# A linear-attention stage on TensorE: the next head's query and key products, now transposed, move between the steps of this head's recurrence, with running-sum decays and stationary sample states

## The chip, the cores and the metric

The kernel runs on the 8 cores of one Trainium2 chip. Each core works on its own data, with no exchange between cores. A core has five engines with a queue each: PE (TensorE, matrix products), DVE (VectorE), ACT (ScalarE), POOL (GpSimd) and SP (SyncE). Here SP and POOL issue the DMAs, and POOL also does one small masking operation. The metric is device time in microseconds (us) of the slowest core.

## The reference

One inference step of one decoder layer, for a prompt group (4 sequences of 2048 rows) and a sample group (128 sequences of 4 new rows, each with a recurrent state of its own). The change is in the gated linear attention (GLA) branch. For each of 4 heads (256 key columns, 512 value columns):

```python
log_a = log_sigmoid(a_lr @ w_a2 + b_a) / 16          # one decay per row and key column
q = q * 256 ** -0.5
b = cumsum(log_a)                                    # inside a chunk of rows
q_dec, k_inv = q * exp(b), k * exp(-b)
k_tail = k * exp(b_last - b)
attn = tril(q_dec @ k_inv.T)
o = attn @ v + q_dec @ S                             # S is 256 x 512, one per sequence and head
S = exp(b_last)[:, None] * S + k_tail.T @ v
o = rmsnorm(o, g_gla_norm) * silu(g)
```

A convolution branch, a gated merge and an MLP follow. They are the same before and after.

## The kernel before

A core owns 1024 prompt rows (eight blocks of 128, `tb` 0 to 7), 64 sample rows (16 sequences of 4, block 8), and 16 x 4 sample states of 512 KB each in float32 (`sg_in` in, `sg_s` out). It also runs through 1024 earlier rows (`x_pre`) in a prefix stage that gives the prompt state `S_all` at its first row.

All engines run lists of instructions in program order, and semaphores tie them together. The stages are: prefix (`pe_prefix`, `act_prefix`, `dve_prefix`), GLA (`pe_gla`, `act_gla`, `dve_gla`), convolution, merge, MLP. A barrier ends each stage.

**Prefix.** SP loads the eight blocks of `x_pre` (`p_x`). POOL loads first `walr`, 16 columns of `w_in`, and then weights in pieces of 16 x 512 columns (`wslot`, 4 MB of float32 read, 2 MB of bf16 written). PE waits for the constants and for `walr` before anything else. Then it transposes four normalised blocks (L688), makes the low-rank decay input (`lowrank`), and starts the key products `pK` (16 products of 128x512 each).

**GLA.** First PE makes all query/key and value products of head 0 (`fill(288)`, L789, 16 products of 128x512 for each of 18 groups). Then each head h has two parts:

- `head_start(h)`: 12 groups of gate products (L810), with the decay work of blocks 8 and 0 between them.
- A loop over the eight blocks. Step `tb` makes the output `O` (three products), the state update `u` (two), and takes two sample sequences: `inter` (QmT stationary, the state S0b moving, 2 products of 512 columns) and `su` (two products). Between these stand nine pieces of four products each (`fill(nf)`) of the next head's query/key and value products. For the next block, the decays are made on the way by float32 products against triangular constants (L830, L831, L835), ACT's exponentials and DVE's scaling, then PE's transposes of q and k (L846).

A sample state takes this way: SP loads it into one of two buffers `S0`, ACT casts it to bf16 (`cast_s0`, L1303), PE makes `inter` and `su`, DVE updates it twice (L1696), SP stores it, waits until the store has landed, and loads the state two later into the same buffer:

```python
                e.wait_ge(*rdd.at(("su", h, s, 1)))
                e.dma_start(out=sg_s[s, h].rearrange("(dc p) v -> p dc v", p=128), in_=S0[s % 2]).then_inc(s0_st[s % 2].sem, 16)
                i = h * 16 + s + 2
                if i < 64:
                    e.wait_ge(*s0_st[s % 2].at((h, s)))
                    e.dma_start(out=S0[s % 2], in_=sg_in[i % 16, i // 16].rearrange("(dc p) v -> p dc v", p=128)).then_inc(s0_ld[s % 2].sem, 16)
```

The order of work on each engine is written out by hand, as nested loops over heads, blocks and places in a step.

Of the kernel before, what the change touches and what calls it, by code (L numbers as in the profile page):

```python
# [13 lines left out]
NT = 1088  # L14
# [14 lines left out]
BLOCK_AT = {2 + 4 * _b: _b for _b in range(9)}  # L29

# [49 lines left out]
def build_program():  # L80
# [19 lines left out]
    vec_t = din("vec_t", [128, 48])  # L100
# [48 lines left out]
    eps_t = at("eps_t", AC + 10784, (1,), F32)  # L149
    one_t = at("one_t", AC + 10816, (1,), F32)  # L150
    vecT = at("vecT", AC + 10848, (48,), F32)
# [31 lines left out]
    wslot += several("wslot2", R2, 2, (16, 512), BF16)  # L183
# [8 lines left out]
    qk, vv = [], []  # L192
    for i, (o_qk, o_vv) in enumerate(((R3 + 4352, R3 + 13568), (R3 + 21760, AC + 14112))):
        qk.append(at("qk%d" % i, o_qk, (9, 512), BF16))
        vv.append(at("vv%d" % i, o_vv, (8, 512), BF16))
    vS = several("vS", R3 + 30976, 2, (512,), BF16)
    gdec = several("gdec", R3 + 33024, 2, (32,), F32)
    o_ss = several("o_ss", R3 + 33280, 4, (4,), F32)
    ATS = at("ATS", R3 + 33408, (128,), BF16)
    qkTS = at("qkTS", R3 + 33664, (4, 128), BF16)  # L200
    ge1 = at("ge1", R4, (256,), F32)
    gnla = at("gnla", R4 + 1024, (256,), F32)
    gerb = at("gerb", R4 + 2048, (256,), F32)
    geb = at("geb", R4 + 3072, (256,), F32)
    genb = at("genb", R4 + 4096, (256,), F32)
    qd = several("qd", R4 + 5120, 2, (256,), BF16)
    ki = several("ki", R4 + 6144, 2, (256,), BF16)
    kt = several("kt", R4 + 7168, 2, (256,), BF16)
    qkT = several("qkT", R4 + 8192, 2, (4, 128), BF16)
    AT = several("AT", R4 + 10240, 2, (128,), BF16)  # L210
    on = several("on", R4 + 10752, 2, (512,), BF16)
    Sbf = several("Sbf", R4 + 12800, 2, (2, 512), BF16)
    QmT = at("QmT", R4 + 16896, (2, 16, 64), BF16)
    Ktm = several("Ktm", R4 + 20992, 2, (256,), BF16)
    S0 = several("S0_", R4 + 22016, 2, (2, 512), F32)
    S0b = several("S0b", R4 + 30208, 2, (2, 512), BF16)
    ktS = at("ktS", R5 + 16384, (256,), BF16)
    junk2 = at("junk2", R5 + 16896, (512,), BF16)
    decS = at("decS", R5 + 17920, (32,), F32)
# [65 lines left out]
    qm_ok = Tally(nc, "s_dve_qm")  # L285
    s0_ld = [Tally(nc, "s_ld_s0_%d" % i, 16) for i in range(2)]
    s0_st = [Tally(nc, "s_st_s0_%d" % i, 16) for i in range(2)]
# [29 lines left out]
    for h in range(4):  # L317
        loads.append((("wv", h), [(w_in_v[:, :, C_V + h * 512:C_V + (h + 1) * 512], 0, 512)]))
    for h in range(4):
        loads.append((("qk", h), [(w_in_v[:, :, C_Q + h * 256:C_Q + (h + 1) * 256], 0, 256),  # L320
                                  (w_in_v[:, :, C_K + h * 256:C_K + (h + 1) * 256], 256, 256)]))
        loads.append((("v", h), [(w_in_v[:, :, C_V + h * 512:C_V + (h + 1) * 512], 0, 512)]))
        loads.append((("g", h), [(w_in_v[:, :, C_G + h * 512:C_G + (h + 1) * 512], 0, 512)]))
# [19 lines left out]
    for i, (key, parts) in enumerate(loads):  # L343
        slot_of[key] = {("qk", 0): 2, ("v", 0): 3}.get(key, i % 2)
        for _ in parts:
            ld_w[slot_of[key]].plan(key)
# [54 lines left out]
    for i in range(3):  # L401
        ring(("malr", i), rdd)

    pn = [0]

# [5 lines left out]
    def qk_out(tb):  # L411
        return pja if tb % 2 else pjd

    def v_out(tb):
        return pjd if tb % 2 else pja

    def plan_proj(h):
        for tb in range(9):
            proj_bank(("qk", h, tb), qk_out(tb))
        for tb in range(9):  # L420
            proj_bank(("v", h, tb), v_out(tb))

# [4 lines left out]
    plan_proj(0)  # L427
    for h in range(4):
        for c in range(4):
            for t in range(3):  # L430
                proj_bank(("g", h, c, t), pja)
        if h:
            plan_one(("onT", h - 1, 8), T0, rdd)
        plan_one(("z", h, 8), 0, rda)
        plan_one(("b", h, 8), 1, rda)
        plan_one(("dec", h, 8), 0, rda)
        plan_one(("z", h, 0), 0, rda)
        plan_one(("qkT", h, 8), T0, rdd)
        plan_one(("b", h, 0), 1, rda)
        plan_one(("dec", h, 0), 0, rda)  # L440
        plan_one(("A", h, 8), 0, rdd)
        plan_one(("qkT", h, 0), T0, rdd)
        B.put(("OS", h), OS, mm, on_ok)
        plan_one(("A", h, 0), 0, rdd)
        if h < 3:
            plan_proj(h + 1)
        for tb in range(8):
            if tb < 7:
                plan_one(("z", h, tb + 1), 0, rda)
            B.put(("O", h, tb), 3, mm, on_ok)  # L450
            on_ok.plan(("O", h, tb))
            plan_one(("u", h, tb, 0), 2, rdd)
            if tb < 7:
                plan_one(("b", h, tb + 1), 1, rda)
                plan_one(("dec", h, tb + 1), 0, rda)
# [4 lines left out]
            if tb < 7:  # L460
                plan_one(("qkT", h, tb + 1), T0, rdd)
# [1636 lines left out]
```

## Time and profile before

| | us |
|---|---|
| median of 3 runs (lowest, highest) | 3111.11 (3110.79, 3116.47) |
| the profiled execution | 3110.44 |
| its span on the slowest core, core 5 | 3108.6 |
| prefix, and head 0's products waiting for weights | 0 to 277.7 |
| head 0's query, key and value products | 277.7 to 340.3 |
| heads 0, 1, 2 | 340.3 to 854.5 |
| head 3, to the last update of a sample state | 854.5 to 1013.7 |
| first product of the convolution stage | 1032.8 |

The span runs from the first to the last instruction of a core; the execution's own time is 1.8 us longer. In rows of a timeline the columns are: start, duration, engine, source line, operation, output<-inputs, shape, count, and in brackets the idle time ahead of it and who ended it.

### The profile page before, as it was taken

What the parts mean: (1) busy time and instruction counts of PE and PEld (TensorE: products, weight loads), DVE (VectorE), ACT (ScalarE), POOL (GpSimd) and SP (SyncE); (2) the same over time, 40 slices, a digit from 0 to 9 for tenths busy, and PEclk for the clock granted to TensorE, in tenths of its full rate; (3) what the DMA queues carried; (4) which work ended last, traced back from release to release, by engine and by line L of the source; (5) the groups of instructions that cost most, each with busy time, mean ns of one, the idle gap of its engine ahead of it and who ended that gap; (6) DMA issues with size and microseconds to landing.
All of it is one profiled execution on the core that took longest, in us unless ns stands there. A gap on an engine that the chain in (4) does not pass through costs nothing.

```text
span 3108.6 us, 46241 instructions; the slowest of 8 cores (3077.2 to 3108.6 us)
## 1 busy us (share of the span) xinstructions
PE 2803.8 (90%) x17092; PEld 1323.9 (43%) x17092; DVE 1129.9 (36%) x1871; ACT 738.6 (24%) x1393; POOL 158.1 (5%) x159
## 2 busy tenths in 40 slices
PE   2899998989986799978899999869999999999995
PEld 1344443434332355534344444334444444444442
DVE  2442152433424122203310222143553643644637
ACT  2441344434353111115431000041001001010012
POOL 0000010111111000000000000000000000000000
PEclk8999999999976899999999999979999999999998
DMA  9159156564564577753333445533343534435353
GB/s 217 28 127 150 21 156 144 134 162 112 157 121 149 133 143 142 142 118 55 55 55 59 77 80 133 107 54 55 55 81 61 77 65 72 69 68 82 55 82 129
DMA packets 225719, 309.50 MB, mean 100 GB/s; under 512 B 10864, under 2 KB 170096, under 8 KB 220673
## 3 DMA queue, kind: packets, MB, share of 16 engines
q0 software_dynamic: 163248, 163.65, 35.5%
q1 hardware_dynamic: 62255, 142.91, 15.1%
q8 instruction: 143, 2.34, 0.3%
q14 instruction: 73, 0.60, 0.1%
HBM read 398.62 MB, written 48.74 MB: 144 GB/s over the span
## 4 chain that ended last, share of the span: by engine, by line
PE 80%; DMA 10%; ACT 4%; issue 3%; DVE 2%; SPq 1%; DVEq 0%; ACTq 0%; POOL 0%; POOLq 0%
PE bank L645 62%; PE tbank L789 3%; PE bank L789 3%; DMA sg_s<-S 3%; DMA S<-sg_in 3%; PE bank L810 2%; PE tbank L810 2%; PE bank L972 2%; DMA wslot<-w_out 2%; DMA walr<-w_in 1%; PE bankOS L876 1%; ACT S0b L1303 1%; DMA wslot<-w_in 1%; ACT f_junk L1096 1%; PE bank L1004 0%
## 5 line engine op out<-in xcount | busy, mean ns | idle before, releaser
L645 PE MATMUL bank<-wslot,fT 128*128 128x512 bf16 (+1 forms) x2304 | 501.3, 379 | 0.0
L645 PE MATMUL bank<-hfT,wslot 128*128 128x512 bf16 (+1 forms) x3072 | 474.7, 318 | 0.8 <-ACT hfT L1121 0.8
L645 PE MATMUL bank<-hT,wslot 128*128 128x512 bf16 (+1 forms) x2560 | 470.8, 345 | 2.5 <-SPq L1993 2.5
L1860 DVE TENSOR_TENSOR x<-bank,x 128x512 f32<-128x512 f32 (+1 forms) x576 | 397.0, 691 | 100.4 <-DVE x L1860 71.1
L645 PEld LDWEIGHTS bank<-wslot,fT 128*128 128x128 bf16 (+1 forms) x2304 | 226.1, 99 | 271.6 <-issue 10.1
L645 PEld LDWEIGHTS bank<-hfT,wslot 128*128 128x128 bf16 x3072 | 230.9, 98 | 246.6 <-issue 5.7
L645 PEld LDWEIGHTS bank<-hT,wslot 128*128 128x128 bf16 x2560 | 218.2, 99 | 243.6 <-issue 11.6
L1441 ACT ACTIVATE xs<-bank 128x512 f32<-128x512 f32 (+1 forms) x192 | 83.9, 471 | 828.5 <-PE bank L645 828.4
L1847 DVE SCALAR_TENSOR_TENSOR fT<-bank,xs 128x512 bf16<-128x512 f32 (+1 forms) x192 | 97.0, 533 | 382.5 <-ACT xs L1441 382.5
L789 PE MATMUL bank<-wslot,hT 128*128 128x512 bf16 (+1 forms) x576 | 147.9, 391 | 0.9 <-DMA wslot<-w_in 0.9
L789 PE MATMUL tbank<-wslot,hT 128*128 128x512 bf16 (+1 forms) x576 | 148.3, 393 | 0.0
L645 PE MATMUL bank<-wslot,mixT 128*128 128x512 bf16 (+1 forms) x576 | 127.4, 383 | 16.7 <-DMA wslot<-w_out 14.7
L1696 DVE SCALAR_TENSOR_TENSOR S<-S,decS,bank 128x512 f32<-128x512 f32 x128 | 94.8, 746 | 90.0 <-PE bank L645 85.9
L645 PE MATMUL bank<-oT,wslot 128*128 128x512 bf16 (+1 forms) x768 | 118.9, 317 | 0.5 <-ACT mixT L1389 0.5
L645 PE MATMUL bank<-cb,wslot 128*128 128x512 bf16 (+1 forms) x768 | 118.6, 317 | 0.0
L1883 POOL DMA_DIRECT2D wslot<-w_in x46 | 52.9, 1153 | 1119.1 <-PE bank L645 491.3
L876 PE MATMUL bankOS<-S0b,QmT 128*64 128x512 bf16 x128 | 46.6, 451 | 67.0 <-ACT S0b L1303 67.0
L645 PEld LDWEIGHTS bank<-wslot,mixT 128*128 128x128 bf16 (+1 forms) x576 | 57.0, 100 | 86.8 <-issue 22.6
L1823 DVE TENSOR_TENSOR m<-bank,sgb 128x512 f32<-128x512 f32 (+1 forms) x48 | 25.6, 534 | 183.1 <-PE bank L645 183.1
L1303 ACT ACTIVATE S0b<-S 128x1024 bf16<-128x1024 f32 x64 | 67.4, 1053 | 77.3 <-DMA S<-sg_in 72.5
L645 PEld LDWEIGHTS bank<-oT,wslot 128*128 128x128 bf16 x768 | 58.0, 98 | 61.1 <-issue 0.7
L645 PEld LDWEIGHTS bank<-cb,wslot 128*128 128x128 bf16 x768 | 57.8, 98 | 60.4
(217 smaller groups left out, 2566.0 us busy)
## 6 DMA issues: line engine op xcount, KB each, us to landing
wslot<-w_ff POOLq DMA_DIRECT2D x32, 2048.0 KB, 15.4
wslot<-w_in POOLq DMA_DIRECT2D x22, 2048.0 KB, 19.6
S<-sg_in SPq DMA_DIRECT2D x64, 512.0 KB, 4.1
sg_s<-S SPq DMA_DIRECT2D x64, 512.0 KB, 3.2
u<-ub SPq DMA_DIRECT2D x256, 100.0 KB, 6.1
wslot<-w_in POOLq DMA_DIRECT2D x24, 1024.0 KB, 16.4
p_x<-x_pre SPq DMA_DIRECT2D x8, 1024.0 KB, 21.9
m_x<-x_main SPq DMA_DIRECT2D x8, 1024.0 KB, 11.0
```

The source lines that it names most:

```text
L645: ins = e.matmul(out, lhsT=l, rhs=r, start=(i == 0), stop=(i == n - 1))
L789: ins = e.matmul(fbank[B.of[key]][0:T, :], lhsT=hT[:, kc, tb * 128:tb * 128 + T], rhs=ws[:, kc, :], start=(kc == 0), stop=(kc == 15))
L810: ins = e.matmul(fbank[B.of[key]][:, 0:n], lhsT=ws[:, kc, c * 128:(c + 1) * 128], rhs=hT[:, kc, c0:c0 + n], start=(kc == 0), stop=(kc == 15))
L876: ins = e.matmul(bankOS[0:64, :], lhsT=QmT[:, dc, s, :], rhs=S0b[s % 2][:, dc, :], start=False, stop=(s == 15 and dc == 1))
L972: ins = e.matmul(bk[32 * j:32 * j + 32, :], lhsT=lhsT, rhs=u4[cc % 2][:, j, c0:c0 + 512], start=(k == 0), stop=(k == 7))
L1096: e.activation(out=junk[0:T, :], in_=x[0:T, :], func=AF.Square, accum_out=s[0:T, 0:1]).then_inc(ss_a.sem, 1)
L1303: e.activation(out=S0b[s % 2], in_=S0[s % 2], func=AF.Copy).then_inc(s0_bf.sem, 1)
L1441: e.activation(out=xs[i % 2][:, 0:n], in_=pbank[B.of[key]][:, 0:n], func=AF.Copy).then_inc(xs_ok.sem, 1)
L1696: e.scalar_tensor_tensor(out=S0[s % 2][:, dc, :], in0=S0[s % 2][:, dc, :], scalar=decS[:, dc * 16 + s:dc * 16 + s + 1], in1=pbank[B.of[key ...
L1847: e.scalar_tensor_tensor(out=fT[:, j, c0:c0 + n], in0=pbank[B.of[key]][:, 0:n], scalar=0.0, in1=xs[i % 2][:, 0:n], op0=ALU.max, op1=ALU.mu ...
L1860: e.tensor_tensor(out=x1[tb][0:T, cg * 512:(cg + 1) * 512], in0=pbank[B.of[key]][0:T, :], in1=x1[tb][0:T, cg * 512:(cg + 1) * 512], op=ALU ...
L1883: e.dma_start(out=dst, in_=src).then_inc(ld_w[slot_of[key]].sem, 16)
```

## The change

It rewrites the GLA stage and shifts some loads ahead of it.

1. Query and key products are made transposed (key columns on the partitions), in six units per head (two halves of 128 columns by row ranges of 384, 384 and 320). DVE scales them by the decays as it reads them from PSUM, so that PE's transposes of q and k go away; only k_tail is transposed back, three transposes per unit.
2. The decays come from one running sum per unit on DVE (`tensor_tensor_scan` with a 0/1 reset mask), a subtraction, and three exponentials on ACT. The float32 products against triangular constants go.
3. The next head's units and value products stand in pieces of about equal work between the steps of this head's recurrence.
4. `inter` takes the state S0b as the stationary operand and four query columns as the moving one: 8 products of 4 columns. The sample output is normalised in its transposed form.
5. Four state buffers in place of two. Four of a head's 16 sequences are taken between the gate products at its start, the others at one or two per step; head 3 takes two per step, and 8 of its 12 gate groups go into its loop.
6. `walr` is loaded from an array in the layout of its tile. The first `wk` load waits for the third block of `x_pre`, and the last four blocks wait for that load. Head 0's query/key weights go to another slot, ahead of two value weights. The barrier between prefix and GLA goes.

```diff
+TQ = ((0, 384), (384, 384), (768, 320))
+UNIT = [(dc, t) for t in range(3) for dc in range(2)]
+POINTS = (1, 1, 1, 1, 1, 1, 1, 2)
...
+    for u, (dc, t) in enumerate(UNIT):
+        n = TQ[t][1]
+        out.append((("z", h, u), 0, 4.8 * n / 512))
+        out.extend((("q", h, u), kc, n / 512) for kc in range(16))
+        if u:
+            turn(u - 1)
+        out.extend((("k", h, u), kc, n / 512) for kc in range(16))
...
+def samples_at(h, tb):
+    if h == 3:
+        return [2 * tb, 2 * tb + 1]
+    first = 4 + 3 * (tb // 2) + 2 * (tb % 2)
+    return [first] if tb % 2 else [first, first + 1]
...
+        def sample(h, s, dc):
+            if dc == 0:
+                if s == 0:
+                    e.wait_ge(*on_ok.at(("intra", h)))
+                e.wait_ge(*s0_bf.at(h * 16 + s))
+                for b in range(4):
+                    for d in range(2):
+                        ins = e.matmul(bankOS[:, b * 64 + 4 * s:b * 64 + 4 * s + 4], lhsT=S0b[s % 2][:, d, b * 128:(b + 1) * 128],
+                                       rhs=qdT[h % 2][:, d, 1024 + 4 * s:1028 + 4 * s], start=(d == 0), stop=(d == 1))
+                ins.then_inc(mm.sem, 1)
...
+                upd(h, tb, 1)
+                fill(2)
+                sample(h, ss[0], 0)
+                fill(3)
+                sample(h, ss[0], 1)
+                fill(4)
+                if len(ss) > 1:
+                    sample(h, ss[1], 0)
+                fill(5)
...
+                ev(0)
+                norm(h, tb)
+                ev(1)
+                ev(2)
                 if tb < 7:
+                    state_bf(h, tb + 1)
+                ev(3)
+                cast(h * 16 + ss[0] + 2)
+                ev(4)
+                ev(5)
+                if len(ss) > 1:
+                    cast(h * 16 + ss[1] + 2)
+                ev(6)
+                ev(7)
...
+            elif key == ("wk", 0):
+                e.wait_ge(*ld_xp[2].at(0))
+            elif key == ("wk", 1):
+                e.wait_ge(*ld_xp[6].at(0))
...
-        for r in range(1, 8):
+        for r in range(1, 4):
+            prefix_rows(r)
+        e.wait_ge(*ld_w[0].at(("wk", 0)))
+        for r in range(4, 8):
             prefix_rows(r)
...
+        for i in range(64):
+            h, s = i // 16, i % 16
+            e.wait_ge(*rdd.at(("su", h, s, 1)))
+            e.dma_start(out=sg_s[s, h].rearrange("(dc p) v -> p dc v", p=128), in_=s0buf(i)).then_inc(s0_st[i % 4].sem, 16)
+            if 4 <= i + 3 < 64:
+                e.wait_ge(*s0_st[(i - 1) % 4].at(i - 1))
+                state_in(i + 3)
```

In the lists of ACT and DVE, `ev(p)` is the work on the groups that piece `p` of the stream completes: for z the exponential and logarithm (ACT) and the running sum and subtraction (DVE), for q three exponentials (ACT) and the scaled reading of q (DVE), for k two scaled readings (DVE), for a gate group the silu (ACT). Nine pieces make a step (the last of the eight in `POINTS` is double). After the loops POOL loads the convolution's weights (`glu`), which now stand behind all of head 3's masked keys (`Ktm`) in its list; before, the first two of them were loaded at the end of head 2 and the start of head 3.

On PE, in a step of head 0's loop. Before: alr gives the decay input, qkT are transposed q and k, vv the values, Sbf the prompt state, the wslot rows are pieces of the next head's products.

```order
L645 MATMUL bank<-w_a2b,alr 128x256
L789 MATMUL tbank<-wslot_43,hT 128x512 x4
L645 MATMUL bank<-vv_107,AT_133 128x512
L645 MATMUL bank<-Sbf_137,qkT_131 128x512 x2
L645 MATMUL bank<-vv_107,kt_129 128x512
L789 MATMUL tbank<-wslot_43,hT 128x512 x4
L830 MATMUL bank<-gnla,cst 128x256
L831 MATMUL bank<-gnla,cst 128x256
L835 MATMUL bank<-cst,gnla 128x2 x2
L645 MATMUL bank<-vv_107,kt_129 128x512
L789 MATMUL tbank<-wslot_43,hT 128x512 x4
L876 MATMUL bankOS<-S0b_144,QmT 64x512 x2
```

After, the third step of the same loop:

```order
L759 MATMUL bank<-qdT_104,kiT_105 128x128 x2
L912 MATMUL bank<-hT,wslot_43 128x384 x5
L759 MATMUL bank<-vv_112,AT_126 128x512
L759 MATMUL bank<-Sbf_141,qdT_104 128x512 x2
L759 MATMUL bank<-vv_112,kt_106 128x512
L912 MATMUL bank<-hT,wslot_43 128x384 x5
L902 MATMUL bank<-alr,w_a2b 128x384
L759 MATMUL bank<-vv_112,kt_106 128x512
L912 MATMUL tbank<-hT,wslot_43 128x384 x2
L985 MATMUL bankOS<-qdT_104,S0b_140 128x4 x8
L759 MATMUL bank<-vS_122,Ktm_125 128x512
```

The float32 products L830, L831 and L835 are gone from the step, the decay input (now L902) belongs to the next head, and the 2 products of 512 columns per sequence have become 8 of 4.

On ACT, in a step of head 3's loop. Before: ge and gnla are the decays of the next block, o_ss the norm of this block's output, S0b the cast of a sample state, Sbf that of the prompt state.

```order
L1227 ACTIVATE ge_120<-bank 128x256
L1231 ACTIVATE gnla<-ge_120,one_t 128x256
L1265 ACTIVATE junk_147,o_ss_115<-bank 128x512
L1267 ACTIVATE o_ss_115<-o_ss_115,eps_t 128x1
L1269 ACTIVATE o_ss_115<-o_ss_115 128x1
L1303 ACTIVATE S0b_144<-S_0_142 128x1024
L1240 ACTIVATE geb<-bank 128x256
L1241 ACTIVATE genb<-bank 128x256
```

After: S0p and S0z are state buffers, and oT is the silu of a gate group.

```order
L1435 ACTIVATE Sbf_141<-S_all 128x1024
L1421 ACTIVATE S0b_139<-S0p_153 128x1024
L1421 ACTIVATE S0b_140<-S0p_154 128x1024
L1385 ACTIVATE oT<-tbank 128x384
L1396 ACTIVATE on_134,o_ss_149<-bank 128x512
L1398 ACTIVATE o_ss_149<-o_ss_149,eps_one 128x1
L1400 ACTIVATE o_ss_149<-o_ss_149 128x1
L1435 ACTIVATE Sbf_142<-S_all 128x1024
```

The casts of the next step's two states now stand at the end of a step, ahead of the norm of the next block's output (L1396 to L1400).

On POOL, the first loads. Before:

```order
L1885 DMA walr<-w_in 128x16x16
L1883 DMA wslot_43<-w_in 128x16x512
L1883 DMA wslot_44<-w_in 128x16x512
L1883 DMA wslot_43<-w_in 128x16x512
L1883 DMA wslot_44<-w_in 128x16x512
```

After:

```order
L2031 DMA walr<-walr_t 128x256
L2021 DMA wslot_43<-w_in 128x16x512
L2021 DMA wslot_44<-w_in 128x16x512
L2021 DMA wslot_43<-w_in 128x16x512
L2021 DMA wslot_44<-w_in 128x16x512
L2021 DMA wslot_92<-w_in 128x16x256 x2
```

`walr` changes from 2048 short runs to 128 longer ones, and head 0's query/key weights (wslot_92) move ahead of the third value load.

## Rows read from the trace of the kernel before

**Rows 1.** DMA queues of the page: packets, MB, share of 16 engines.

```profile
q0 software_dynamic: 163248, 163.65, 35.5%
q1 hardware_dynamic: 62255, 142.91, 15.1%
```

**Rows 2.** Stages: us, busy PE, PEld, DVE, ACT, POOL (instructions), clock, DMA share, GB/s.

```profile
277.70:340.30 62.60, 62.58 (x288) 28.24 (x288) 7.98 (x10) 4.78 (x8) 0.00 (x0) 1.00 0.74 109
340.30:512.00 171.70, 155.82 (x763) 69.34 (x763) 66.05 (x120) 73.01 (x141) 16.94 (x18) 0.93 0.45 114
683.70:854.50 170.80, 158.12 (x774) 70.29 (x775) 68.00 (x123) 74.51 (x145) 19.28 (x20) 0.94 0.59 141
854.50:1013.70 159.20, 115.80 (x478) 51.58 (x477) 58.83 (x114) 71.23 (x141) 20.48 (x20) 0.69 0.55 133
```

**Rows 3.** Timeline of the start, ACT and PE.

```profile
19.09 1.91 ACT L1096 ACTIVATE hn<-p_x 128x2048 bf16<-128x2048 f32 x1 [3.22 <-DMA p_x<-x_pre]
...
44.95 2.97 PE L688 MATMUL tbank<-ident_b,hn 128*128 128x128 bf16 x24 [44.95 <-DMA walr<-w_in]
...
51.32 1.90 ACT L1096 ACTIVATE hn<-p_x 128x2048 bf16<-128x2048 f32 x1
...
69.61 5.13 PE L645 MATMUL bank<-hpT,wslot 128*128 128x512 bf16 x16
```

**Rows 4.** Timeline of PE in one step of head 0's loop.

```profile
430.29 0.69 PE L645 MATMUL bank<-w_a2b,alr 17*128 17x256 f32 x2
430.92 1.04 PE L789 MATMUL bank<-wslot,hT 128*128 128x512 bf16 x4
431.79 0.38 PE L645 MATMUL bank<-vv,AT 128*128 128x512 bf16 x1
...
435.92 0.62 PE L876 MATMUL bankOS<-S0b,QmT 128*64 128x512 bf16 x2
436.47 0.39 PE L645 MATMUL bank<-vS,Ktm 64*128 64x512 bf16 x1
436.79 1.04 PE L789 MATMUL tbank<-wslot,hT 128*128 128x512 bf16 x4
...
444.81 0.69 PE L645 MATMUL bank<-w_a2b,alr 17*128 17x256 f32 x2
```

**Rows 5.** The chain of waits in head 0's loop: start, us, what.

```profile
464.16 11.03 DMA S<-sg_in
```

**Rows 6.** Groups by line: count | busy us, mean ns of one | idle before.

```profile
L1002 PE MATMUL bank<-hp_tail,wslot 128*128 128x32 bf16 x512 | 17.8, 176 | 0.0
L1002 PEld LDWEIGHTS bank<-hp_tail,wslot 128*128 128x128 bf16 x512 | 16.4, 96 | 3.8
L1508 DVE TENSOR_TENSOR_SCAN cum<-ones_t,nla 128x512 f32<-128x512 bf16 x16 | 19.6, 1224 | 27.4 <-ACT nla L1150 27.4
L1150 ACT ACTIVATE nla<-nla,one_t 128x512 f32<-128x512 f32 x16 | 11.5, 722 | 1.5
L1696 DVE SCALAR_TENSOR_TENSOR S<-S,decS,bank 128x512 f32<-128x512 f32 x128 | 94.8, 746 | 90.0 <-PE bank L645 85.9 <-ACT S0b L1303 1.7 <-issue 0.7
L1290 ACT ACT_TABLE_LOAD x20 | 25.7, 1283 | 21.9 <-PE bank L810 21.7
```

**Rows 7.** Timeline of head 3's loop: SP, ACT and DVE.

```profile
966.24 0.38 SPq L1941 DMA_DIRECT2D S<-sg_in  x1
...
969.04 0.60 ACT L1265 ACTIVATE junk<-bank 128x512 bf16<-128x512 f32 x1 [0.41 <-PE bank L645]
...
970.58 0.75 DVE L1668 SCALAR_TENSOR_TENSOR on<-bank,o_ss,ggn_b 128x512 bf16<-128x512 f32 x1 [0.20 <-ACT o_ss L1269]
970.61 1.06 ACT L1303 ACTIVATE S0b<-S 128x1024 bf16<-128x1024 f32 x1 [0.20 <-DMA S<-sg_in]
```

**Rows 8.** Timeline where the convolution stage begins, DVE and PE.

```profile
1012.90 0.75 DVE L1696 SCALAR_TENSOR_TENSOR S<-S,decS,bank 128x512 f32<-128x512 f32 x1
...
1032.79 1.08 PE L991 MATMUL bank<-cst,sct 128*128 128x128 f32 x4 [17.78 <-DMA sct<-sc_in]
```

More of the change, by code:

```diff
@@ L342, in build_program @@
     slot_of = {}
-    for i, (key, parts) in enumerate(loads):
-        slot_of[key] = {("qk", 0): 2, ("v", 0): 3}.get(key, i % 2)
+    older = {}
+    turns = 0
+    in_slot = [None, None]
+    for key, parts in loads:
+        if key == ("qk", 0):
+            slot_of[key] = 2
+        else:
+            slot_of[key] = turns % 2
+            older[key] = in_slot[turns % 2]
+            in_slot[turns % 2] = key
+            turns += 1
         for _ in parts:
@@ L541, in build_program @@
                     ring(("f2", g, half, tb, cg), rdd)
-    for k in range(2, 10):
+    for k in range(3, 10):
         for _ in range(4):
@@ L873, in inter @@
-        def inter(h, s):
-            e.wait_ge(*s0_bf.at((h, s)))
-            for dc in range(2):
-                ins = e.matmul(bankOS[0:64, :], lhsT=QmT[:, dc, s, :], rhs=S0b[s % 2][:, dc, :], start=False,
-                               stop=(s == 15 and dc == 1))
-            ins.then_inc(mm.sem, 1)
-        def supd(h, s, dc):
-            key = ("su", h, s, dc)
-            free(e, key)
-            group(e, key, pbank[B.of[key]], [(Ktm[s % 2][0:64, dc * 128:(dc + 1) * 128], vS[h % 2][0:64, :])])
@@ L913, in pe_gla, with fill @@
-        fill(288)
-        for h in range(4):
-            nf = 4 if h < 3 else 0
-            head_start(h)
-            e.wait_ge(*qm_ok.at((h, 1)))
-            for tb in range(8):
-                s = 2 * tb
+        for key, i, _ in stream_steps(0):
+            product(key, i)
+        for h in range(4):
+            for n in range(len(gates_at_start(h))):
+                if n >= 4:
+                    sample(h, (n - 4) // 2, n % 2)
+                gate(h, n)
+                if n == 0:
+                    if h:
+                        square_sum(h - 1)
+                    scores(h, 8)
+                if n == 1:
+                    scores(h, 0)
+                if n == 2:
+                    intra(h)
+            for tb in range(8):
+                def fill(p):
+                    a, b = CHUNK[h, tb, p]
+                    for key, i, _ in STEPS[h][a:b]:
+                        product(key, i)
+                ss = samples_at(h, tb)
@@ L1639, in a5, with masked @@
+        def masked(h, tb):
+            T = rows(tb)
+            key = ("A", h, tb) if tb < 8 else ("AS", h)
             e.wait_ge(*mm.at(key))
@@ L1708, in dve_gla, with ev @@
-            a3(h, 8)
-            a4(h, 8)
-            a3(h, 0)
-            a5(h, 8)
-            a4(h, 0)
-            a5(h, 0)
-            for tb in range(8):
-                s = 2 * tb
-                ev(h, tb, 0)
+                sum_os(h - 1)
+            masked(h, 8)
+            masked(h, 0)
+            if h:
+                normed_os(h - 1)
+            intra_os(h)
+            for n in range(4, len(gates_at_start(h))):
+                sample(h, (n - 4) // 2, n % 2)
+            for tb in range(8):
+                def ev(p):
+                    a, b = CHUNK[h, tb, p]
+                    for key in completed(STEPS[h][a:b]):
+                        projected(key)
+                ss = samples_at(h, tb)
+                if tb < 7:
+                    masked(h, tb + 1)
+                ev(0)
```

1094 lines of the change are left out of this document (570 added, 524 removed).

## Prediction

> **What bounds the kernel now.** The stages first [rows 2]. Behind 340.3 us a head takes 171 us, head 3 takes 159, and all four together about a fifth of the span (673 of 3108.6). PE is busy for 91% of heads 0 to 2, but only 73% of head 3 at a mean clock of 0.69. No other engine passes 45%, and the DMA share stays under 0.6. So heads 0 to 2 are near PE's own work, and head 3 waits for something else.
>
> One step of head 0's loop in the timeline shows the first [rows 4]: 14.52 us from one `a1` to the next, with no idle time. Four stream products take 0.87, and a product of 512 columns alone 0.22; `inter` takes 0.55, one `su` product 0.32. Eight such steps are 116 us; with the gates the head comes to about 152, so some 19 us are stalls.
>
> The chain of waits names them. After one store a state load took 11.03 us [rows 5], while weights were on the same DMA engines. With two buffers PE stands for all of that.
>
> Head 3 has no stream, and with some 40 us of gates its eight steps still take about 15 each. A way through one: store, load (966.24 to 970.6, 4.4 us), cast 1.06, products, two updates of 0.75 [rows 6, 7], two sequences per buffer pair. The start shows a third limit: PE's first transposes wait until 44.95 for `walr` [rows 3].
>
> **The change part by part.**
>
> *Start.* `walr` no longer holds PE. What is late next is the fourth block of `x_pre`: ACT waits for the second until 19.09 [rows 3], so at 4 to 5.5 us each (my estimate for 1 MB) the fourth comes near 27 to 30. From ACT's pass over the fourth block to the first key product it is 69.61 − 51.32 = 18.3 us [rows 3], and I keep that. 27.3 + 18.3 = 45.6: **−24.0 us**. The `wk` load waits for the third block (about 23); its 4 MB cost 35.5% x 3108.6 us x 2.1 / 163.65 MB = 14.2 us of DMA [rows 1] and it lands near 41. Blocks 5 to 8 follow, 1 MB each, at 3.3 us or more (the price per MB of the other queue, below), just ahead of their use. Bounds: nothing more than 10 us if they come late; 28 if the fourth block comes at 23.
>
> *Seam.* PE's work does not change; the barrier goes (chosen: 1 us), and head 0's query/key load adds 14 us of DMA beside `m_x`, which may hold a transpose for about 1 us: **+0.3**. GLA begins at 254.
>
> *Head 0's stream.* Before, 288 products in 62.6 us, 0.217 each [rows 2]. Now the q and k units are 64 x 1088 columns, the work of 136 products of 512, 29.5 us; the values stay at 144, 31.2; six z products at 0.63 x 384/256 = 0.95 (0.79 at 320 columns), from the 256-column row [rows 4], 5.4; 18 transposes, 1.5 by their columns (up to 2.4). That is 67.6, **+5.4** with a small end. A unit's chain (exponential and logarithm at ¾ of 0.72 each, scan ¾ of 1.22, subtraction ¾ of 0.75, three exponentials of 0.54, of which the first two are waited for is about 4 to 5 us [rows 6], and PE's unit 6.3, so PE covers it. Uncovered it would cost the difference of each lateness, at most 6 x 2 us.
>
> *Heads 0 to 2, PE's own work.* Gates: 136 products' worth, 29.5; with four sequences (4.0) and the small groups, 36. A step: stream 67.6/8 = 8.4, plus 0.6 for switches of the weights (chosen; a piece behind a short operation takes some 0.1 longer); scores 0.2, O 0.65 (three products of 0.217), two updates 0.44, transposes 0.3 by their columns; 1.5 sequences. A sequence is two `su`, 0.64, and eight products of 4 columns, which the trace of before does not have. The nearest rows are 512 products of 32 columns with a weight load each, in 17.8 us, 0.035 each [rows 6]: 0.28, and I take 0.35 with a wait. The upper bound is a whole weight load each, 8 x 0.096 = 0.77 [rows 6]. The step is 12.1, eight 97, the head **133**.
>
> The Trainium skill (TensorE: Matmul & The Clock Gate, section LDWEIGHTS) says that loading a stationary operand takes its columns divided by 1.2 in ns, 107 ns for 128, whatever the moving side does; an estimate from that page is 0.86 us for a sequence's eight, against 0.55 for the two products before, so that stationary states would cost PE time. Here 512 such loads and their products together took 0.035 us each [rows 6], which is a third of it, and I follow the row.
>
> *Heads 0 to 2, stalls.* With four buffers PE no longer stands behind a store. But `cast` for the sequence three ahead of the first of a pair stands in the same step as the update that frees its load. By my sum of the step's pieces SP issues that load 7.4 us into the step, and ACT comes to the cast at 8.8. Uncontended the load lands 4.4 later (11.8), and ACT's delay hides in the pieces. In a head's first step the next value weights are on the DMA engines; at 9 to 11 us [rows 5] the cast ends near 17.5, the z of unit 1 is queued behind it on ACT, and the scores of the next step share its PSUM bank: PE stands about 6 us, once per head. VectorE: a unit is scan 0.92, subtraction 0.53, three readings 1.6, so 3.1; 1.4 units per step are 4.4, the other work (two updates, norm, three sample updates of 0.75 [rows 6], masks) 5.2. 9.6 of 12.1 in the first five steps, with waits for ACT between: 5 us per head. After a stall PE runs at half clock for a while (mean 0.93 [rows 2]): 3 us. Sum 14 (from 0, if all hides, to 30), the head **147**, three 441 against 514.2: **−73.2**.
>
> *Head 3.* Its gates are mostly in the loop, PE's work is 6.6 us per step, and DMA needs 2.1 MB x 3.28 us (15.1% x 3108.6 / 142.91 MB [rows 1]) = 6.9. Neither decides. A chain through the step does: update of the first sequence, store and load issue 0.4 [rows 7], load 4.4, cast 1.06, then, because it is behind the cast on ACT, the norm of the next block (Square to the scaled output 2.3 [rows 7], plus a table load 1.28 [rows 6], since silu has taken the table), then, because it is behind that on DVE, two updates 1.4: 10.8 us. Where a silu stands between cast and norm (three steps), 1.28 + 0.5 more, 12.5. Seven rounds: 4 x 10.8 + 3 x 12.5 = 80.7. The first update comes 18 us after the head's start (four gate groups 10.4, one output, norm and updates 7.5), the last one 1.5 after the seventh round: 100.2 against 159.2: **−59**. Bounds: 90 (no table loads) and 125 (load at 8 us).
>
> *Convolution start.* From the last sample update 19.9 us pass to its first product [rows 8], a load behind the barrier. Now `glu` weights stand behind head 3's masked keys and share the DMA with that load: **+7** (0 to 14).
>
> Sum: −24.0 + 0.3 + 5.4 − 73.2 − 59 + 7 = −143.5. The profiled execution took 3110.4 us, 0.7 below the median: **2967 us**.
>
> **The rivals.**
>
> *PE's own work binds.* All of the 14 us hides. For it: slack in the banks, and steps of before without idle time [rows 4]. Against: the load of 11 us [rows 5]. 3 x 14 = 42 less, 2925.
>
> *VectorE and ACT bind.* At 9.6 of 12.1, each wait for ACT goes to PE, because updates use only two banks. If steps of the first five keep 14.5 us plus the jam, heads gain 15 each over mine: 3012. DVE's 66 us of 171 [rows 2] speak against it, its uneven spread for it.
>
> *Weight loads do not hide.* A sequence's eight cost 0.77: 48 x 0.42 = 20, so 2987. Speaks for it that the moving side has only 4 columns; against it, the 32-column row. The rule on LDWEIGHTS named above in the Trainium skill belongs here.
>
> *Four buffers do not end the jam.* Two more loads in flight only lengthen each. Heads 0 to 2 then keep loops near 131: 3 x 20 = 60 more, 3027.
>
> *Slower.* The chain of head 3 through cast, norm and update rules all 31 rounds of steps. A round is 6.4 us plus the load. My heads have 13.9 per step, head 3 11.5; the gain of 143 is gone when 24(x − 13.9) + 7(x − 11.5) = 143, x = 18, a load of 11.6 us in every step. The worst of the trace is 11.03 [rows 5], in one of a head's 16 loads or so. At 13 us it gives 3154.
>
> **How the numbers follow.** Chances: my forecast 0.57 (its own range 2935 to 3000), PE's work 0.15, VectorE 0.16, weight loads 0.05, jam 0.03, slower 0.04. The range for 8 in 10 reaches past PE's work (2925) by the start's bound, and past VectorE (3012) by head 3's: 2905 to 3030. A measurement of this kernel can tell about 0.2%, 6 us. All cases but the last are faster: 0.95 faster, 0.01 same, 0.04 slower.
>
> **What would show it.** PE's first transposes near 18 us, the first key product near 46. GLA from 254, gates of head 0 from 322, heads 147 apart, one wait of some 6 us in each first step, behind a cast. Eight 4-column products in about 0.3 us. In head 3 the chain of waits runs load, cast, norm, update, with 11 to 12.5 us per step; the last update near 864, the convolution near 890. It would be wrong above all if ACT's casts wait in more than one step of a head, or if VectorE's idle time in the first five steps is near zero.

## The result, and the profile after

The changed kernel takes 3039.3 us, 0.977 of the time before (95% interval 0.974 to 0.980). That is the median of three executions (3035.4, 3039.3 and 3044.7 us); a fourth, in which one die ran at a lower clock, is left out, as such executions are in every comparison below. The execution of 3044.7 us is the profiled one; its slowest core, core 1, has a span of 3043.1 us. The forecast was 2967, with a range up to 3030: faster, as foreseen, but only half as much.

The stages of core 1 (span, PE busy, PEld, DVE, ACT, POOL, clock, DMA share, GB/s), to be held against [rows 2]:

```profile
253.66:320.40 66.74, 66.74 (x364) 35.06 (x365) 20.67 (x36) 19.75 (x50) 0.85 (x1) 1.00 0.28 40
320.40:484.30 163.90, 137.81 (x840) 71.34 (x840) 66.07 (x111) 68.33 (x131) 23.50 (x24) 0.94 0.69 145
811.00:919.10 108.10, 72.67 (x430) 35.61 (x428) 46.12 (x79) 55.31 (x80) 16.27 (x17) 0.77 0.50 141
924.00:965.00 41.00, 0.89 (x5) 0.85 (x6) 2.99 (x9) 0.00 (x0) 1.15 (x1) 0.50 1.07 174
965.00:3043.00 2078.00, 1948.28 (x12941) 937.58 (x12939) 757.68 (x1261) 330.55 (x643) 66.79 (x64) 0.97 0.46 84
```

GLA begins near 253, the gates of head 0 at 320.4, both within 2 us of the forecast. The three heads then take 490.6 us, 164 each and not 147. PE has 137.8 us of work in head 0, against 155.8 before, so 26 us of the head are idle; before the change it was 16 (171.7 − 155.8). Head 3 takes 108 us where 100 was foreseen. Behind it PE does almost nothing for 41 us, while the DMA engines are busy all the time (a share of 1.07 in this view).

| part | forecast | measured on core 1 | missed by |
|---|---|---|---|
| up to the gates of head 0 | 322 | 320.4 | −1.6 |
| heads 0 to 2 | 441 | 490.6 | +49.6 |
| head 3, to the last update | 100.2 | 108.1 | +7.9 |
| start of the last update to the first convolution product | 26.9 | 45.7 | +18.8 |
| the rest | 2075.8 | 2079.0 | +3.2 |

The sum is 77.9; 3044.7 − 2967 is 77.7. What PE waits for in head 0, in us in total, times, and the longest:

```profile
PE bank L759 <- ACT tA L1330: 10.9, 2, 9.2
PE tbank L1004 <- DVE on L1774: 5.3, 1, 5.3
PE bank L759 <- DVE S_all L1816: 3.6, 2, 1.9
PE bank L759 <- ACT rS L1411: 2.8, 1, 2.8
PE tbank L923 <- DVE oT L1782: 1.6, 2, 0.9
```

Here `S_all` is the update of the prompt state, `rS` the inverse root for the samples' norm at a head's start, and `oT` the gated output. The first two waits are 16 of the 26 us. The view names the exponential of a z product (`tA`) and the normalised output (`on`) as releasers, but both are short operations. What held them is seen one engine further. The timeline of ACT at the end of the first step and in the sixth (start, duration, and in brackets the idle time ahead with what ended it):

```profile
364.57 1.04 ACT L1421 ACTIVATE S0b<-S0q 128x1024 bf16<-128x1024 f32 x1
378.59 1.06 ACT L1421 ACTIVATE S0b<-S0q 128x1024 bf16<-128x1024 f32 x1 [12.98 <-DMA S0q<-sg_in]
379.55 0.47 ACT L1330 ACTIVATE tA<-bank 128x384 f32<-128x384 f32 x1
...
445.54 1.06 ACT L1421 ACTIVATE S0b<-S0p 128x1024 bf16<-128x1024 f32 x1 [12.80 <-DMA S0p<-sg_in]
446.50 0.58 ACT L1396 ACTIVATE on<-bank 128x512 bf16<-128x512 f32 x1
```

and PE, DMA issues of POOL and of SP at the same places:

```profile
355.47 1.20 POOL L2021 DMA_DIRECT2D wslot<-w_in  x1 [12.88 <-PE bank L759]
427.10 1.20 POOL L2021 DMA_DIRECT2D wslot<-w_in  x1 [8.65 <-PE bank L912]
```
```profile
365.60 0.67 SPq L2077 DMA_DIRECT2D S0q<-sg_in  x1
...
430.85 0.82 SPq L2077 DMA_DIRECT2D S0p<-sg_in  x1
```
```profile
368.36 0.91 PE L902 MATMUL bank<-alr,w_a2b 17*128 17x384 f32 x2
...
380.17 0.37 PE L759 MATMUL bank<-qdT,kiT 128*128 128x128 bf16 x2 [9.18 <-ACT tA L1330]
...
449.02 0.58 PE L1004 MATMUL tbank<-ident_b,on 128*128 128x128 bf16 x4 [5.34 <-DVE on L1774]
```

ACT stands at the cast of a state whose load is late (issued at 365.60, there at 378.5; issued at 430.85, there at 445.4), although either state is used only in the step after the next. Behind the cast in ACT's list stand operations that PE does need. Some 10 and 4 us before these loads POOL issued 4 MB of weights, the next head's value weights at 355 and its gate weights at 427. The Trainium skill (PSUM — Partial Sum Buffer, section Engine vs sequencer instructions) says that the queues of ScalarE, VectorE and GpSimd are strictly first in, first out. The trace agrees: `tA` starts 0.96 us behind the start of a cast that it does not depend on, though the product that it reads had ended near 369.3 (L902 in PE's rows).

The end of head 3 in the chain of waits (start, us, what):

```profile
905.66 5.83 DMA S0z<-sg_in
...
911.63 0.04 ACT S0b L1421
...
912.60 0.68 ACT on L1396 x2
913.34 1.28 ACT L1398
...
916.06 0.75 DVE S0z L1824
...
918.37 0.75 DVE S0z L1824
...
919.64 12.40 DMA sg_p<-S_all
...
933.27 30.49 DMA sct<-sc_in
```

This is the round that the prediction described: load, cast, norm with a table load (the 1.28 us), update. Behind it a store of 512 KB takes 12.4 us and a load of 240 KB 30.5. POOL issues `glu` weights at that very place (the first row), and whether they are the reason is tested below; in the chain of the kernel before, with no weights there, the two took 3.7 and 13.4 (the last two rows):

```profile
906.95 3.50 POOL L2021 DMA_DIRECT2D wslot<-w_in  x3
```
```profile
1014.18 3.71 DMA sg_p<-S_all
...
1019.00 13.44 DMA sct<-sc_in
```

### The profile page after: what moved, and what is told of

Its sections match the earlier page's. It is cut to its first block, busy times and chain, and to the rows that moved or that the text cites. A ratio compares the mean times of both kernels' runs of the same rounds, so it can differ in the third digit from the quotient of the medians.

```text
span 3043.1 us, 46315 instructions; the slowest of 8 cores (3011.5 to 3043.1 us)
## 1 busy us (share of the span) xinstructions
PE 2707.2 (89%) x17312; PEld 1320.9 (43%) x17312; DVE 1131.7 (37%) x1851; ACT 714.6 (23%) x1329; POOL 156.5 (5%) x159
## 4 chain that ended last, share of the span: by engine, by line
PE 79%; DMA 10%; ACT 5%; issue 3%; DVE 2%; SPq 1%; DVEq 0%; ACTq 0%; POOLq 0%
PE bank L759 63%; DMA S0q<-sg_in 2%; PE tbank L944 2%; PE bank L944 2%; PE bank L1073 2%; PE bank L912 2%; PE tbank L933 2%; DMA wslot<-w_out 2%; PE bank L933 2%; PE tbank L912 2%; DMA sct<-sc_in 1%; DMA sg_s<-S0q 1%; DMA p_x<-x_pre 1%; DMA m_x<-x_main 1%; DMA wslot<-w_in 1%
## 5 line engine op out<-in xcount | busy, mean ns | idle before, releaser
L1956 DVE TENSOR_TENSOR m<-bank,sgb 128x512 f32<-128x512 f32 (+1 forms) x48 | 25.6, 533 | 182.8 <-PE bank L759 182.8
L759 PE MATMUL bank<-vS,Ktm 64*128 64x512 bf16 x128 | 53.2, 415 | 41.2 <-DVE S0z L1824 16.4
L2021 POOL DMA_DIRECT2D wslot<-w_ff x32 | 30.3, 946 | 989.3 <-PE bank L759 958.5
L2028 POOL TENSOR_SCALAR Ktm<-kt,cst 64x256 bf16<-64x256 bf16 x64 | 58.6, 918 | 416.8 <-PE bank L759 408.6
L933 PE MATMUL bank<-wslot,hT 128*128 128x512 bf16 (+1 forms) x288 | 74.1, 394 | 2.6 <-ACT vv L1377 2.6
L933 PE MATMUL tbank<-wslot,hT 128*128 128x512 bf16 (+1 forms) x288 | 73.0, 387 | 3.6 <-ACT vv L1377 3.6
```

The costliest lines, as they stand in the source:

```text
L759: ins = e.matmul(out, lhsT=l, rhs=r, start=(i == 0), stop=(i == n - 1))
L933: ins = e.matmul(fbank[B.of[key]][0:T, :], lhsT=hT[:, i, tb * 128:tb * 128 + T], rhs=slot(("v", h))[:, i, :], start=(i == 0), stop=(i == 15))
L1956: e.tensor_tensor(out=m1[i][:, 0:n], in0=pbank[B.of[key]][:, 0:n], in1=sgb[:, c, c0:c0 + n], op=ALU.mult).then_inc(rdd.sem, 1)
L2021: e.dma_start(out=dst, in_=src).then_inc(ld_w[slot_of[key]].sem, 16)
L2028: e.tensor_scalar(out=Ktm[s % 2][0:64, :], in0=kt[h % 2][0:64, 8, :], scalar1=cst[0:64, K_RM + s:K_RM + s + 1], scalar2=None, op0=ALU.mult ...
```

## The experiments

Cores differ by some 30 us in span, so stages are told as medians over all eight cores: when GLA begins, the length of a head (24 values, from one `intra` product to the next), head 3 from there to the last update of a state, the gap from that to the first product of the convolution, each from one profiled execution, and the time of the whole as the median of the executions.

| kernel | GLA | head | head 3 | gap | time |
|---|---|---|---|---|---|
| changed | 252.9 | 161.6 | 96.0 | 44.0 | 3039.3 |
| cast of the pair's second state later | 252.8 | 156.9 | 76.7 | 42.8 | 3006.6 |
| casts of the odd steps later too | 252.0 | 143.8 | 76.1 | 41.3 | 2974.5 |
| value weights cut | 253.2 | 153.3 | 95.6 | 43.0 | 3010.3 |
| `glu` loads elsewhere | 252.4 | 160.6 | 101.8 | 26.9 | 3028.8 |
| all edits | 252.4 | 141.1 | 79.3 | 11.8 | 2938.3 |
| all but the one at a head's start | 251.7 | 144.2 | 82.7 | 11.3 | 2952.2 |

**The cast behind the norm.** Is it ACT's list that carries the late load to PE?

```diff
                 norm(h, tb)
+                while late:
+                    cast(late.pop())
...
                 if len(ss) > 1:
-                    cast(h * 16 + ss[1] + 2)
+                    late.append(h * 16 + ss[1] + 2)
```

> The cast for the second sequence of a pair moves behind the norm of the next step on ScalarE; nothing else changes. Theory A (a late state load stops ScalarE's list, and z of the next unit and the norm are queued behind the cast): the two long waits of TensorE in heads 0 to 2 (9 to 11 us for z's exponential, 3 to 5 us for the norm) shrink to under 3 us together, a head takes 150 to 153 us instead of 164, head 3 loses the norm and its table load from its round (12.7 us to about 10) and ends 18 to 20 us sooner; 2990 us in all (2980 to 3000). Theory B (VectorE and ScalarE have no room in the steps, the late load only shows where): heads stay at 160 or more, head 3 changes by under 8 us; 3025 us or more.

0.9675 of the time before (0.965 to 0.970). Head 3 lost 19 us, as theory A said. A head lost only 5. The wait for `tA` fell from 10.9 to 0.7 us, but two others grew. Waits of PE in head 0, and ACT in that kernel:

```profile
PE tbank L933 <- ACT vv L1377: 5.9, 1, 5.9
PE tbank L923 <- DVE oT L1785: 5.6, 2, 4.7
```
```profile
382.27 1.06 ACT L1421 ACTIVATE S0b<-S0p 128x1024 bf16<-128x1024 f32 x1 [1.48 <-DMA S0p<-sg_in]
383.23 0.47 ACT L1330 ACTIVATE tA<-bank 128x384 f32<-128x384 f32 x1
...
445.74 1.06 ACT L1421 ACTIVATE S0b<-S0q 128x1024 bf16<-128x1024 f32 x1 [3.66 <-DMA S0q<-sg_in]
446.70 0.58 ACT L1377 ACTIVATE vv<-tbank 128x512 bf16<-128x512 f32 x1
```

The stop had moved to the next cast in the list, that of an odd step, which stood in front of the next `tA` and of a value copy. So neither theory's time held (3006.6 us, between A's 2980 to 3000 and B's 3025): A's mechanism did, with a second place of the same kind.

**The casts of the odd steps too.** That reading is tested by moving these as well.

```diff
-                cast(h * 16 + ss[0] + 2)
+                if h < 3 and tb in (1, 3, 5):
+                    late.append(h * 16 + ss[0] + 2)
+                else:
+                    cast(h * 16 + ss[0] + 2)
```

> As the run with the later cast, and the cast in the odd steps of heads 0 to 2 moves behind the norm of the next step as well. Theory A (every long wait left inside a head is ScalarE standing at a cast whose state load is late): the waits for the value copy (6 to 7 us) and for the gated output (4.7) go below 1.5 each, a head takes 147 to 152 us instead of 157 to 160, head 3 is as before it; 2985 us (2976 to 2992). Theory B (VectorE's and ScalarE's own work takes the room): heads stay at 155 or more, 3000 or more.

0.9568 (0.955 to 0.959), 143.8 us per head: theory A, and somewhat better than it said. ACT and DVE do the same work; only the place of a cast in a list has changed. What is left in head 0:

```profile
PE bank L759 <- DVE S_all L1822: 4.0, 2, 2.3
PE tbank L923 <- DVE oT L1788: 3.0, 2, 2.2
PE bank L759 <- ACT rS L1411: 2.8, 1, 2.8
PE tbank L933 <- ACT vv L1377: 1.4, 1, 1.4
```

The value copy's wait is under the 1.5 expected (2.6 in head 1), the gated output's, 3.0, is over it. Both `S_all` and `rS` were there before.

**Fewer value weights.** The other half of the cause: why is the load late? This kernel leaves out most of the value weights of heads 1 to 3, so it serves as a probe only.

```diff
+            if key[0] == "v" and key[1] > 0:
+                parts = [(src[:, :, 0:64], c0, 64) for src, c0, n in parts]
```

> The value weights of heads 1 to 3 are loaded in 64 of their 512 columns (the rest of the products use old weights, so part of the computation is left out); the gate weights still load in full. Theory A (the long state load is one that shares the DMA engines with the value weights): the state load in the first step takes 5 to 6 us instead of 12.9, the 9 to 11 us wait of TensorE in the first step goes below 2, the wait in the fifth step (behind the gate weights) stays at 3 to 5; heads 153 to 155 us, 3013 us in all. Theory B (the state load is long because stores and loads of four buffers share the queue): the state load stays above 10 us, and so does the wait; 3038 or more.

0.9685 (0.966 to 0.971), 153.3 us per head. In the first step the cast, for a load that was issued at 365.75, now stands here; the second row is that in the sixth (`tb` 5, the fifth in the expectation's count from 0), behind the gate weights that still load in full:

```profile
371.86 1.06 ACT L1421 ACTIVATE S0b<-S0q 128x1024 bf16<-128x1024 f32 x1 [6.10 <-DMA S0q<-sg_in]
...
436.97 1.06 ACT L1421 ACTIVATE S0b<-S0p 128x1024 bf16<-128x1024 f32 x1 [10.98 <-DMA S0p<-sg_in]
```

The load took 6.1 us in place of 12.9, and one in the same kernel that still had weights beside it (issued at 424.11) took 12.8. That is theory A, but PE's wait in the first step fell to 3.8 us on this core and not below 2: 6 us are late enough for ACT. Behind the gate weights the wait for `on` stays at 3.5, as A said. The Trainium skill (DMA: Bandwidth & Descriptors, section Queues, rings and completion order) says that each DMA engine takes turns, packet by packet, between the queues that have work. The trace agrees as far as it goes: with another queue's 4 MB in flight the load takes 2.1 times as long.

**The first `glu` loads elsewhere.** Now the gap behind head 3.

```diff
             if h < 3:
                 load(("v", h + 1))
+            else:
+                load(("glu", 0))
...
+        e.wait_ge(*ld_sct[0].at(0))
+        e.wait_ge(*ld_sct[1].at(1))
```

> The first convolution weights are loaded early in head 3, the second behind the history loads of the convolution; heads 0 to 2 are untouched. Theory A (the weights that are loaded at the end of head 3 share the DMA engines with the last stores and with the load that the convolution waits for): from the last state update to the first product of the convolution 19 to 24 us instead of 45, head 3 longer by 0 to 6 us; 3021 us (3015 to 3027). Theory B (the gap is made by the barrier, the last stores and SP's own 3.3 MB copy ahead of the history load): the gap stays at 38 us or more; 3036 or more.

0.9743 (0.971 to 0.977). The gap fell from 44.0 to 26.9, head 3 grew by 5.8. Theory A, though the gap stays above its 24 us and the time of 3028.8 above its 3027. The last store took 6.5 us here, not 12.4. What is left in the gap, from the timeline of SP; the load `sct` still took 19.7 us:

```profile
922.39 0.42 SPq L2098 DMA_DIRECT2D sg_p<-S_all  x1
929.27 0.71 SPq L2103 DMA_DIRECT2D sc_s<-sc_in  x1
930.09 1.06 SPq L2109 DMA_DIRECT2D sct<-sc_in  x2
```

`sc_s`, a copy of 3.3 MB, stands just ahead of it, as it did before the change.

**All edits, and all but one.** Besides both cast edits and the `glu` loads, the copy `sc_s` moves behind the history loads, and at a head's start the sum of squares of the last head's samples stands one gate group ahead of the scores, since PE waited there 2.8 us for `rS` (a silu's table load, then that of the root):

```diff
-        e.dma_start(out=sc_s[:, 0:26, :], in_=sc_in[:, 4:30, :]).then_inc(st_sc.sem, 16)
...
         hist(1)
+        e.wait_ge(*ld_sct[0].at(0))
+        e.wait_ge(*ld_sct[1].at(1))
+        e.dma_start(out=sc_s[:, 0:26, :], in_=sc_in[:, 4:30, :]).then_inc(st_sc.sem, 16)
...
-                if n == 0:
-                    if h:
-                        square_sum(h - 1)
-                    scores(h, 8)
-                if n == 1:
-                    scores(h, 0)
-                if n == 2:
-                    intra(h)
+                if n == 0 and h:
+                    square_sum(h - 1)
+                if n == 1:
+                    scores(h, 8)
+                if n == 2:
+                    scores(h, 0)
+                if n == 3:
+                    intra(h)
```

> All edits together: both later casts, the first convolution weights early in head 3 and the next behind the history loads, SP's 3.3 MB copy behind the history loads too, and at a head's start the sum of squares of the samples one gate group ahead of the scores. Theory A (the waits have separate causes and add up): heads 145 to 149, last state update to first product of the convolution 10 to 17 us instead of 45, 2950 us (2938 to 2962). Theory B (the history load waits for the barrier and its own latency, and the steps are filled by VectorE): heads 152 or more, the gap 25 or more, 2985 or more.

0.9449 (0.943 to 0.946): 2938.3 us, 101 less than the changed kernel, at the fast edge of A's range (2938 to 2962); a head, 141.1, is shorter than its 145 to 149. The gap is 11.8. SP and PE there, and one head of it:

```profile
851.66 0.91 SPq L2114 DMA_DIRECT2D sct<-sc_in  x2
858.83 0.70 SPq L2120 DMA_DIRECT2D sc_s<-sc_in  x1
```
```profile
858.41 1.09 PE L1092 MATMUL bank<-cst,sct 128*128 128x128 f32 x4 [10.05 <-DMA sct<-sc_in]
```
```profile
478.34:623.07 144.73, 130.30 (x813) 68.66 (x821) 67.21 (x116) 64.14 (x126) 19.39 (x20) 0.98 0.72 166
```

With neither the copy nor weights beside it the history load takes 6.4 us (from 851.66 in the chain of waits). Without the edit at a head's start:

> All edits of the fastest run but the one at a head's start. Theory A (the 2.8 us that TensorE waits there for the samples' norm are lost time): heads 147.5 to 150, 2947 us (2941 to 2952). Theory B (what is won there comes back as waits in the steps behind): heads 144 to 147, within 5 us of 2938.

2946 to 2967 us, 0.947 of the time before (0.940 to 0.953). Against the 2937 to 2938 of all edits that is not clear: the kernel before took 3109 to 3135 beside these executions and 3107 to 3112 beside those, and the two intervals overlap. A head is 3.1 us longer, near the 2.8 of theory A, and the wait of 2.8 for `rS` stands again at the start of heads 1 and 2; but at 144.2 the heads are as short as B had them. So the edit's worth in time stays open. Head 3 is 3.4 longer too, which no theory named.

**What shortened the start.** The change also moved PE's wait for `walr` behind the transposes. Six kernels undo edits of the start; each is read from one execution. First the layout of `walr`, then the wait of the first weight load for the third block of `x_pre`, then both.

```diff
-        e.dma_start(out=walr.rearrange("p a b -> p (a b)"), in_=walr_t).then_inc(ld_walr.sem, 16)
+        e.dma_start(out=walr, in_=w_in_v[:, :, C_ALR:C_ALR + 16]).then_inc(ld_walr.sem, 16)
```
```diff
             elif key == ("wk", 0):
-                e.wait_ge(*ld_xp[2].at(0))
+                pass
```

> Only the load of the decay's first weights goes back to 2048 short runs of w_in. Theory A (those short runs land at about 45 us whatever else is loaded, but transposes no longer wait for them): the product with them starts at 45 instead of 35.6, GLA begins 8 to 10 us later (262 to 264), 3052 us. Theory B (the start was shortened by the order of x blocks and weights alone, and without the weights beside it the load lands before 35): GLA begins at 253 to 256, no change.

> Only the wait of the first weight load for the third block of x_pre is taken away; the decay's first weights still come from their own array. Theory A (it is the order of the weight load and the x blocks that shortens the start): the fourth block's transposes, at 32 us after the change, come at 40 or later, and GLA begins at 258 to 266 instead of 253. Theory B (the layout of the decay's weights shortens it): GLA begins at 251 to 256.

> Both edits of the start are undone at once: the decay's first weights come in 2048 short runs, and the first weight load does not wait for the third block of x_pre. Each alone moved the begin of GLA by 3 us at most. Theory A (the short runs are slow only beside the weights, so either edit is enough): they land at about 43 us as before the change, the product with them starts at 44 or later instead of 35.6, GLA begins at 261 to 266. Theory B (the place of TensorE's wait, now behind the transposes, is all that counts): they land before 38 and GLA begins at 253 to 258.

Theory A fell three times, and GLA began where B had it, within 0.3 us. GLA began at 256.3, 255.6 and 256.8 on the slowest core (medians 254.8, 253.7, 252.6). The short runs landed in 24.3 us with no weight load issued at the start and in 24.7 beside one, not in the 43.0 of before, and PE needs them only near 37 in these kernels. Then the second weight load's wait was undone as well, PE's wait put back ahead of the transposes, and last SP's wait:

```diff
         for r in range(1, 4):
             prefix_rows(r)
-        e.wait_ge(*ld_w[0].at(("wk", 0)))
         for r in range(4, 8):
             prefix_rows(r)
```

> The start with three edits undone: the decay's first weights in 2048 short runs, and neither of the first two weight loads waits for x_pre. With one of the two weight loads beside them the short runs landed in 24.7 us. Theory A (two loads of 4 MB beside them make the 43 us of before): they land at 38 to 45 us, the product with them starts at 38 to 46 instead of 35.6, GLA begins at 258 to 268. Theory B (something else held them): they land below 30 us, and GLA begins at 255 to 258.

> As the run before, and TensorE waits for the decay's first weights ahead of its transposes again. Theory A (short runs beside two weight loads, and the wait in front of the transposes, make the start of before): the first transposes at 40 to 46 us, GLA begins at 270 to 280. Theory B (the place of the wait counts only when the weights are late, and they are not): first transposes at 20 to 30, GLA at 256 to 262.

> As the run before, and the last four blocks of x_pre no longer wait for the first weight load on SP, so that all eight are issued within 10 us as before the change. Theory A (the eight blocks and the weights together hold the short runs, and the wait on SP is the part that shortens the start): the short runs land at 40 us or later, first transposes at 40 to 46, GLA begins at 272 to 280, 3060 to 3068 us. Theory B (something else of the change shortens it, as the later place of head 0's weights): they land below 30, GLA begins at 258 to 263.

GLA began at 259.1, 260.8 and 277.0 (medians 258.6, 260.1, 274.3). The short runs landed in 24.5 and 25.7 us, and in 42.2 only when SP no longer held back the last four blocks. That is theory B twice in what it says of the landing and the transposes (in the first GLA began 1.1 us past its range), and theory A in the last, though not its time of 3060 to 3068. PE's first transposes in the last two runs:

```profile
27.49 2.97 PE L804 MATMUL tbank<-ident_b,hn 128*128 128x128 bf16 x24 [27.49 <-DMA walr<-w_in]
```
```profile
43.97 2.97 PE L804 MATMUL tbank<-ident_b,hn 128*128 128x128 bf16 x24 [43.97 <-DMA walr<-w_in]
```

So of some 21 us, 14 stand with SP's wait, once the others are undone. Whether it would have been enough alone was not tried. The last kernel's time, 3053.7 us, is only 14 above the changed one's: its heads are 2.5 us shorter (159.1), and they are shorter in all six of this series (158.8 to 160.3). Why stays open; cores and executions scatter by as much.

## Why the prediction was wrong, by its own steps

- **Start, −24.0.** It came to −25 (−23 in the medians of the cores): GLA at 253 (254 foreseen), and ahead of it, in PE's timeline, the first transposes at 18.3 (18) and key products at 43.3 (45.6):

```profile
18.29 1.86 PE L804 MATMUL tbank<-ident_b,hn 128*128 128x128 bf16 x16 [18.29 <-DVE hn L1616]
...
43.28 3.63 PE L759 MATMUL bank<-hpT,wslot 128*128 128x512 bf16 x16
```

  The size was right, and in part by luck. ACT's pass over the fourth block began at 26.5, near the 27.3 foreseen, but it stood behind ACT's own copy of the second block's transposes (25.6) and not behind the load. The step began with `walr` that "no longer holds PE" and did not price the edits that see to that. The runs show that its layout is worth 2 us at most (GLA 1.9 later with it undone, none with the first weight load's wait undone as well), and that the short runs are late when eight blocks of `x_pre` and two weight loads share the DMA engines with them (42.2 us), not with four blocks and the same two loads (24.5 and 25.7). Eight blocks without the weights were not tried.
- **Seam and head 0's stream, +0.3 and +5.4.** The stream took 66.7 us, foreseen 67.6.
- **PE's own work, 133 us per head.** Right: 137.8 us busy at a mean clock of 0.94, where 3 us had been set aside for the clock, and 130.3 at 0.98 in the fastest kernel. Eight products of 4 columns take 0.28 us (from 331.53 to the next product at 331.81), where 0.35 was taken. The estimate from the rule of the Trainium skill that the prediction weighed there (TensorE: Matmul & The Clock Gate, section LDWEIGHTS) is 0.86; the measurement decides against it here.
- **Stalls in heads 0 to 2, 14 us per head. This step failed.** They came to 26, and with the lower clock the head to 164. The mechanism that was named, a cast behind a late load with z queued behind it, is what happened, but it was sized at 6 us once per head and cost 16 in two places of head 0. The prediction itself had named casts that wait in more than one step of a head as the sign that it would be wrong above all. Three things were wrong in it: the load was issued 10.9 us into the step (which begins at 354.75 in PE's timeline) and not 7.4, it took 12.9 and not 9 to 11, and the gate weights at 427 do in the sixth step what the value weights do in the first, which was not looked for. The runs give the price: with casts that stop nothing, a head takes 143.8 us, 18 less. Another 2.8 us, the samples' norm at a head's start, were in no term. The 5 us for VectorE were about right: what PE waited for DVE's `S_all` and `oT` comes to 5.2.
- **Head 3, −59.** Its chain was right link by link in five of the seven rounds; in the other two PE's gate products stand where the load should. Its length was 108 and not 100: the loads of the chain took 4.8 to 6.4 us and not 4.4, the rounds 12.7 in the mean and not 11.5. Taking the norm out of the round, the runs took 19 us off.
- **Convolution start, +7 (0 to 14). This step failed too**, in size: it came to +26. The prediction had the `glu` weights share with one load of 240 KB. They share also with the last store, which the barrier waits for (12.4 us against 3.7 before, 6.5 with the weights moved), and the load itself rose from 13.4 to 30.5. The run that moves them takes 17 us off, and the gap is another 15 shorter with all edits, where the copy `sc_s` stands behind the load.
- **The rivals.** PE's own work (2925) was not reached even with all edits, where a head is still 141 us. VectorE as the bound (3012) is refuted: with the same work on it a head takes 143.8 us. Weight loads that do not hide (2987) are refuted by the 0.28 us. Four buffers that do not end the jam (3027) came nearest in time, and in half of its mechanism: the loads did get longer, and PE's idle time in head 0 rose from 16 to 26 us. But in heads 0 to 2 it is ACT that stands behind a state now, and PE waits for what is queued there. The slower case needed rounds of 18 us; head 3's were 12.7.

## What to carry to other kernels

An operation that waits for a DMA is to stand in an engine's list as late as its consumer allows, behind everything that others wait for; a deeper prefetch helps little if the list that it feeds is read in order (four buffers in place of two left PE idle for longer here). When a wait is priced, look for every transfer that shares its time, at each place of a period and not at one, and ask for the next operation of the same kind in the list, where the stop goes when the first is moved. Loads that nobody needs yet should wait for the one that is on the path.

## What was not expected of the hardware

The load of `walr` in 2048 short runs landed in 24.3 to 25.7 us beside four blocks of 1 MB and none to two weight loads, and in 42.2 to 43.0 beside eight blocks and two weight loads (slowest core of each run). A state of 512 KB took 4.8 to 6.4 us in the chain of head 3, among its like, and 12.4 to 14.6 when it was issued soon behind one weight load, in the first and the sixth steps of heads 0 to 2 (core 1). The eight weight loads of `inter` each show 96 ns of their own, yet PE goes on to the next product 0.28 us after the first of the eight products.
